# A second chunk of an output projection as seven half-wide products, with the pairs' sums formed earlier

## The chip, the core and the metric

The kernel runs on one core of a Trainium2 chip. The metric is the device time of one launch in microseconds, as the median of several runs.

## What is computed

One layer on x of 512 positions by 2048 channels. The part that the change touches is the merge of four branch outputs under sigmoid gates, and the projection of the merged result by `w_o`:

```python
h = rms_norm(x, norm_mix_pre)
merged = jax.nn.sigmoid(h @ w_gate[0] + b_gate[0]) * y_a
merged = merged + jax.nn.sigmoid(h @ w_gate[1] + b_gate[1]) * y_b
merged = merged + jax.nn.sigmoid(h @ w_gate[2] + b_gate[2]) * y_c
merged = merged + jax.nn.sigmoid(h @ w_gate[3] + b_gate[3]) * y_d
x = x + rms_norm(merged @ w_o, norm_mix_post)
h2 = rms_norm(x, norm_ffn_pre)
gu = h2 @ w_ffn_in
x = x + rms_norm((silu(gu[..., :D_FF]) * gu[..., D_FF:]) @ w_ffn_out, norm_ffn_post)
```

Before it stand the input projection and the four mixers (spatial gating, windowed attention, trailing means, a causal convolution).

## The kernel before

Activations lie with channels on the 128 partitions and the 512 positions along the free axis, so x is 16 tiles of 128x512. Every fp32 product is made of three fp16 matmuls (high by high, high by low, low by high). So every weight block goes through a **high** half on ScalarE (`hi(u)`, line 669, fp32 to fp16 with a scale) and a **low** half on VectorE (`lo(u)`, line 1189, the rest). A weight block of 128x1024 is a unit. Units are numbered in the order of use, and the semaphores `hi_ready`, `lo_ready` and `unit_done` count them. The fp16 halves lie in a ring of four slots, so `hi(u)` also waits until TensorE is done with unit u-4. The fp32 blocks arrive by DMA from the SyncE queue into eight staging slots, and each load waits for the block that had its slot.

A **chunk** is 256 output channels by all 2048 input channels. There are two ways to compute it:

- **Plain**: four units, two output tiles of 16 x 3 = 48 matmuls, each 512 columns wide (lines 2048 to 2050), 96 matmuls in all.
- **Strassen form** (`strassen`): seven units of 8 x 3 = 24 matmuls, each 256 columns wide (lines 2055 to 2057), 168 in all. The seven products need four sums of the weight quarters (`make_s3`, `make_s2`, `make_s1`, `make_s4`, lines 1206 to 1222, on VectorE), four sums of the activation halves in `tset`, and at the end the combination of the products in PSUM: ScalarE copies a bank three times (`keep_product`, line 892) and VectorE adds (`c22_c21`, lines 1227 and 1228; `c12_c11`, line 1232). TensorE may begin the seventh product, u+6, only after the first addition of `c22_c21`, since that frees its PSUM bank (`c_read`).

The **gates** are the stage before the projection: for each output pair jj of 0 to 7 and each of the four branches j a gate chunk and then a short branch product. 30 of these 32 gate chunks are in Strassen form. After the fourth branch (j = 3) the pair's merged result is complete in the fp32 tile `acc`. In the next gate (jj + 1, j = 0) it is split: `merged_high` on ScalarE (line 884) and `merged_low` on VectorE (line 1580) write the fp16 set `merged`. The branch product of j = 3 is the shortest: 6 matmuls, against 24 for the others.

The program of each engine is written out by hand and runs in that order. In a gate VectorE does: `lo(u+4)`, `lo(u+5)`, `make_s4`, for j = 0 `merged_low`, `lo(u+6)`, `make_s3` of the following gate, `lo(u+7)`, `c22_c21`, a scaling, `lo(u+8)`, `lo(u+9)`, `make_s2`, `c12_c11`, a scaling, `make_s1`, `lo(u+10)`, `lo(u+11)`, `merge` (lines 1561, 1569).

The **projection** takes chunks 0 and 1 of `w_o` plain and chunks 2 to 7 in Strassen form. The latter need the activation sums of the merged pairs, eight of them, in `tset`. `m_sums(i)` forms them on VectorE: it adds high and low of `merged` back together (line 1623, 128x1024) into one of three buffers `t_m`, and takes four differences of 128x256 (lines 1238 to 1244). ScalarE then writes the high half (`t_high_merged`, line 922) and VectorE the low half (`m_t_low`, line 1248). Sums 0 to 2 are formed in the gates jj = 3, 4, 5 at j = 1, in the place after `lo(u+10)`; sums 3 to 7 are formed while the two plain chunks run. `tset` holds the sums of h until the last gate's fifth product. TensorE waits for all eight low halves before chunk 2. The first plain tile (`first_o_tile`) takes the merged pairs one by one, and waits for each pair's low half (`m_lo`); the last pair has 42 matmuls of the tile before it. GpSimd adds up the squares of the outputs in `std` (line 642), for the norm; ScalarE makes them with a copy of each output tile (`norm_tile`, lines 935 and 936).

Of the kernel before, what the change touches and what calls it, by code (L numbers as in the profile page):

```python
# [70 lines left out]
BRANCHES = (3, 1, 0, 2)  # L71
PLAIN_G, PLAIN_O, PLAIN_FFN = 2, 2, 4
PIECES = (8, 7, 7)
# [130 lines left out]
def block_program(nc, x, w_in, w_gate, w_branch, w_c, w_o, w_ffn_in, w_ffn_out, vecs_d, rows_d, ws_d,  # L204
                  out, x2_spill, t_spill, y_spill):
    with ExitStack() as ctx:
        def sb(name, shape, dt):
            return ctx.enter_context(nc.sbuf_tensor(name, shape, dt))
# [20 lines left out]
        rinv_sb = sb("rinv_sb", [P, S], F32)  # L229
        std = sb("std", [P, S], F32)  # L230
        lnstat = sb("lnstat", [P, NB, 6], F32)
# [35 lines left out]
        acc = view(region_f, E + 6 * S, 2 * S, F32, "p (t s) -> p t s", t=2)  # L267
        t_m = [view(region_f, i, 2 * S, F32, "p (q s) -> p q s", q=4) for i in (E, E + 2 * S, E + 4 * S)]
        wq_e = view(region_f, E, K2 // 2, F16, "p (u l n) -> p u l n", u=4, l=2)
# [131 lines left out]
        def _(sp):  # L401
# [50 lines left out]
            for c in range(PAIRS):  # L452
                if c == PLAIN_O:
                    sp.wait_ge(unit_done, U_O)
                    for r in range(2):
                        sp.dma_start(res[:, 8 * r:8 * r + 8, :], x[:, 8 * r:8 * r + 8, :]).then_inc(res_landed[r], 16)
                if c >= PAIRS - 4:
                    load(q, w_ffn_in[c - PAIRS + 4])
                    q += 1
                for i in range(4):  # L460
                    load(q + i, w_o[4 * c + i])
                q += 4
# [112 lines left out]
        def _(pool):  # L575
# [43 lines left out]
            for phase in range(2):  # L619
# [10 lines left out]
                if phase == 0:  # L630
                    pool.wait_ge(m_lo, KT)
                else:
                    pool.wait_ge(sum_ready, 2)
# [19 lines left out]
        def _(act):  # L653
# [240 lines left out]
            def gate(jj, j):  # L894
                b, (u, cs) = BRANCHES[j], gate_at(jj, j)
                col = V_BG + b * KT + 2 * jj
                if jj == 0:
                    tasks(2 * (N_IN + j))
                keep_product(u, cs, 1)
                hi(u + 4)  # L900
                hi(u + 5)
                keep_product(u + 2, cs, 0)
                if j == 0:
                    merged_high(jj - 1)
                hi(u + 6)
                hi(u + 7)
                keep_product(u + 4, cs, 2)
                hi(u + 8)
                hi(u + 9)
                act.wait_ge(gate_scaled, 2 * cs + 1)  # L910
                nc.scalar.activation(cb[:, 1, :], cb[:, 1, :], ACT.Sigmoid, bias=vecs[:, col + 1:col + 2]).then_inc(sig_ready, 1)
                hi(u + 10)
                act.wait_ge(gate_scaled, 2 * cs + 2)
                nc.scalar.activation(cb[:, 0, :], cb[:, 0, :], ACT.Sigmoid, bias=vecs[:, col:col + 1]).then_inc(sig_ready, 1)
                hi(u + 11)

            for jj in range(PAIRS):
                for j in range(0 if jj else PLAIN_G, 4):
                    gate(jj, j)
            def t_high_merged(i):  # L920
                act.wait_ge(t_made, KP + i + 1)
                nc.scalar.activation(tset[:, :, i, 0, :], t_m[i % 3], ACT.Copy).then_inc(t_hi, 1)

            act.wait_ge(unit_done, DONE[U_O - 4])
            for i in range(3):
                t_high_merged(i)
            merged_high(PAIRS - 1)

# [11 lines left out]
            load_sqrt_table()  # L940
            t_high_merged(3)
            u = U_O
            hi(u + 4)
            t_high_merged(4)
            hi(u + 5)
            norm_tile(u + 1, mix, V_POST, 0, 0)
            t_high_merged(5)
            hi(u + 6)
            t_high_merged(6)
            hi(u + 7)  # L950
            norm_tile(u + 3, mix, V_POST, 1, 0)
            t_high_merged(7)
            hi(u + 8)
            hi(u + 9)
            norm_tile(u + 5, mix, V_POST, 2, 1)
            hi(u + 10)
            act.wait_ge(osq_used, 2 * PLAIN_O - 1)
            keep_product(O_UNIT[PLAIN_O], CS_O, 1)
            hi(u + 11)
            norm_tile(u + 7, mix, V_POST, 3, 1)  # L960
            act.wait_ge(m_lo, KT)
# [213 lines left out]
        def _(dve):  # L1175
# [70 lines left out]
            def t_low(i, t, done):  # L1246
                dve.wait_ge(t_hi, done)
                V.tensor_tensor(tset[:, :, i, 1, :], t, tset[:, :, i, 0, :], ALU.subtract).then_inc(t_lo, 1)
# [368 lines left out]
            def m_sums(i):  # L1617

                t = t_m[i % 3]
                dve.wait_ge(m_lo, 2 * i + 2)  # L1620
                if i >= 3:
                    dve.wait_ge(t_lo, KP + i - 2)
                V.tensor_tensor(t.rearrange("p (h r) s -> p h r s", h=2), merged[:, :, :, i, 0, :], merged[:, :, :, i, 1, :],
                                ALU.add).then_inc(dve_step, 1)
                dve.wait_ge(dve_step, step.up())
                sum_halves(t)

            def m_t_low(i):
                t_low(i, t_m[i % 3], KP + i + 1)

# [4 lines left out]
            def gate(jj, j):  # L1635
# [7 lines left out]
                if j == 0:  # L1643
                    merged_low(jj - 1)
                lo(u + 6)
                if following:
# [9 lines left out]
                if following:  # L1656
                    make_s2(*following)
                c12_c11(u, cs)
                scale_gate(0, 3 * cs + 3)
                if following:  # L1660
                    make_s1(*following)
                lo(u + 10)
                if j == 1 and 3 <= jj < 6:
                    m_sums(jj - 3)
                lo(u + 11)
# [6 lines left out]
            merged_low(PAIRS - 1)  # L1672
            m_t_low(0)
            m_sums(3)
            m_t_low(1)
            m_sums(4)
            m_t_low(2)
            lo(U_O + 4)
            m_sums(5)
            m_t_low(3)  # L1680
            lo(U_O + 5)
            m_sums(6)
            m_t_low(4)
            lo(U_O + 6)
            m_sums(7)
            m_t_low(5)
            lo(U_O + 7)
            u = O_UNIT[PLAIN_O]
            make_s3(u, CS_O)
            m_t_low(6)  # L1690
            lo(u)
            m_t_low(7)
            lo(u + 1)
# [346 lines left out]
        def _(pe):  # L2040
# [246 lines left out]

            def strassen(s, u, cs, first=False, units=0, chunks=0, turn=None):

# [4 lines left out]
                product(u, Q1, lambda i: s[:, 1, 0, i], True)  # L2294
                pe.wait_ge(lo_ready, at(u + 2, units, turn))
                if not first:
                    pe.wait_ge(c_read, at(3 * cs - 1, 3 * chunks, turn))
# [69 lines left out]
            for c in range(PLAIN_O):  # L2367
# [7 lines left out]
                plain_tile(u + 2, 1, merged, wq)  # L2375
            pe.wait_ge(t_lo, 2 * KP)
            for c in range(PLAIN_O, PAIRS):
                strassen(merged, O_UNIT[c], CS_O + c - PLAIN_O)
            keep_clock(8)
# [195 lines left out]
```

## Time and profile before

| | |
|---|---|
| median of 3 runs | 2442.09 us (2441.65 to 2443.48) |
| the profiled execution, its own time | 2441.22 us |
| its span, first to last instruction | 2439.4 us |
| TensorE busy | 2420.3 us, 99% |
| VectorE busy | 2114.5 us, 87% |
| ScalarE busy | 1188.4 us, 49% |
| GpSimd busy | 117.2 us, 5% |
| mean granted clock of TensorE | 0.998 of full |

The profiled execution has 1.8 us around its span, and its time lies 0.87 us below the median. In the profile PE is TensorE, PEld its weight loads, DVE is VectorE, ACT ScalarE, POOL GpSimd, SPq the queue of SyncE.

How to read the rows of the next section. A row of the **timeline** has the start in us from the span's start, the busy time in us, engine, line, operation, what it writes and reads, its shape and how many instructions are merged in it. A bracket at its end gives the idle time of the engine before it and what released it. Matmuls are pipelined: a 512-wide one shows 0.38 us busy while the next starts 0.216 us after it, so distances of starts count. VectorE's instructions overlap in the same way by some 0.08 us. A row of the **windows** gives a stretch, its length, and then for PE, PEld, DVE, ACT and POOL the busy us and the number of instructions, then the granted clock as a share of full, the DMA share and GB/s. A row of the **waits** gives who waited, for whom, the sum in us, how many times, and the longest.

### The profile page before, as it was taken

Reading aid. Unit: us, or ns where it says so; the run is one execution under the profiler, and the core shown is the slowest. Engines: PE = TensorE matmul, PEld = TensorE weight load, DVE = VectorE, ACT = ScalarE, POOL = GpSimd, SP = SyncE. Lnnn points to the kernel's source line nnn. Section 1 sums busy time; section 2 is a strip of 40 time slices with the busy share of each in tenths; the row PEclk is TensorE's granted clock in tenths of the full one; section 3 lists DMA queues with packets and bytes.
Section 4 is the critical chain, followed back from the end, with each engine's and each line's share of the span. In section 5 each row is a group of like instructions: output and inputs, shape, how many; then the busy total and the mean of one; then the engine's idle time right before and its main releaser. Section 6 shows DMA issues by size and latency. Waiting matters only on the chain.

```text
span 2439.4 us, 46238 instructions
## 1 busy us (share of the span) xinstructions
PE 2420.3 (99%) x19615; PEld 1907.9 (78%) x19615; DVE 2114.5 (87%) x2304; ACT 1188.4 (49%) x1437; POOL 117.2 (5%) x91
## 2 busy tenths in 40 slices
PE   9999999999999999999999999999999999999998
PEld 5444458888888888768648888888888888888887
DVE  7996888888888888798898999999999998877776
ACT  5235544444444444556565545555555554444443
POOL 0000120000000000011410000000000000000011
PEclk9999999999999999999999999999999999999999
DMA  6222323333233233334333333333333346433336
GB/s 261 104 104 95 139 79 122 108 116 112 106 122 106 107 123 109 145 138 143 109 130 113 138 135 115 138 132 118 138 130 120 138 152 253 142 120 125 133 114 250
DMA packets 98363, 322.15 MB, mean 132 GB/s; under 512 B 9632, under 2 KB 26400, under 8 KB 96800
## 3 DMA queue, kind: packets, MB, share of 16 engines
q1 hardware_dynamic: 98208, 320.00, 37.0%
q8 instruction: 107, 1.75, 0.3%
q14 instruction: 48, 0.39, 0.0%
HBM read 296.37 MB, written 23.59 MB: 131 GB/s over the span
## 4 chain that ended last, share of the span: by engine, by line
PE 85%; DVE 10%; issue 2%; ACT 2%; DMA 1%; POOL 0%; SPq 0%; DVEq 0%; ACTq 0%; POOLq 0%
PE psum L2055 17%; PE psum L2057 17%; PE psum L2056 17%; PE psum L2048 6%; PE psum L2050 6%; PE psum L2049 6%; PE psum L2405 5%; PE psum L2407 5%; PE psum L2406 5%; DVE wq L1189 2%; DVE region_f L1420 1%; DVE region_f L1748 1%; DVE work L1561 0%; DMA region_f<-x_t 0%; DVE stage L1212 0%
## 5 line engine op out<-in xcount | busy, mean ns | idle before, releaser
L669 ACT ACTIVATE wq<-stage 128x1024 f16<-128x1024 f32 (+1 forms) x764 | 783.6, 1030 | 680.8 <-DVE stage L1212 281.9
L1189 DVE SCALAR_TENSOR_TENSOR wq<-stage,wq 128x1024 f16<-128x1024 f32 (+1 forms) x764 | 909.6, 1200 | 221.4 <-ACT wq L669 216.3
L2055 PE MATMUL psum<-region_t,wq 128*128 128x256 f16 x2432 | 662.9, 273 | 0.0
L2056 PE MATMUL psum<-region_t,wq 128*128 128x256 f16 x2432 | 662.9, 273 | 0.0
L2057 PE MATMUL psum<-region_t,wq 128*128 128x256 f16 x2432 | 662.9, 273 | 0.0
L2055 PE MATMUL psum<-region_f,wq 128*128 128x256 f16 x1824 | 497.2, 273 | 1.6 <-DVE work L1227 1.3
L2057 PE MATMUL psum<-region_f,wq 128*128 128x256 f16 x1824 | 497.2, 273 | 0.0
L2056 PE MATMUL psum<-region_f,wq 128*128 128x256 f16 x1824 | 497.2, 273 | 0.0
L2056 PEld LDWEIGHTS psum<-region_t,wq 128*128 128x128 f16 x2432 | 238.0, 98 | 27.6
L2055 PEld LDWEIGHTS psum<-region_t,wq 128*128 128x128 f16 x2432 | 238.0, 98 | 27.5
L2057 PEld LDWEIGHTS psum<-region_t,wq 128*128 128x128 f16 x2432 | 238.0, 98 | 27.5
L2048 PE MATMUL psum<-region_f,wq 128*128 128x512 f16 x656 | 249.2, 380 | 1.0 <-DVE wq L1189 0.9
L2049 PE MATMUL psum<-region_f,wq 128*128 128x512 f16 x656 | 249.1, 380 | 0.0
L2050 PE MATMUL psum<-region_f,wq 128*128 128x512 f16 x656 | 248.9, 379 | 0.0
L2405 PE MATMUL psum<-region_f,wq 128*128 128x256 f16 x873 | 238.0, 273 | 1.3 <-DVE wq L1189 1.3
L2406 PE MATMUL psum<-region_f,wq 128*128 128x256 f16 x873 | 238.0, 273 | 0.0
L2407 PE MATMUL psum<-region_f,wq 128*128 128x256 f16 x873 | 238.0, 273 | 0.0
L892 ACT ACTIVATE work<-psum 128x256 f32<-128x256 f32 x228 | 87.2, 383 | 300.0 <-PE psum L2057 263.2
L2055 PEld LDWEIGHTS psum<-region_f,wq 128*128 128x128 f16 x1824 | 178.4, 98 | 27.7 <-DVE wq L1189 3.1
L2056 PEld LDWEIGHTS psum<-region_f,wq 128*128 128x128 f16 x1824 | 178.4, 98 | 23.9
L2057 PEld LDWEIGHTS psum<-region_f,wq 128*128 128x128 f16 x1824 | 178.4, 98 | 20.6
L1206 DVE TENSOR_TENSOR stage<-stage 128x1024 f32<-128x1024 f32 (+1 forms) x100 | 119.6, 1196 | 6.3 <-DMA stage<-w_ffn_out_chunks 6.3
(285 smaller groups left out, 2917.1 us busy)
## 6 DMA issues: line engine op xcount, KB each, us to landing
stage<-w_ffn_in_chunks SPq DMA_DIRECT2D x176, 512.0 KB, 4.1
stage<-w_gate_chunks SPq DMA_DIRECT2D x128, 512.0 KB, 4.2
stage<-w_ffn_out_chunks SPq DMA_DIRECT2D x64, 448.0 KB, 3.6
stage<-w_in_chunks SPq DMA_DIRECT2D x52, 512.0 KB, 5.6
stage<-w_o_chunks SPq DMA_DIRECT2D x32, 512.0 KB, 4.2
stage<-w_ffn_out_chunks SPq DMA_DIRECT2D x32, 512.0 KB, 3.7
stage<-w_branch_chunks SPq DMA_DIRECT2D x24, 512.0 KB, 3.5
t_spill<-region_f SPq DMA_DIRECT2D x22, 512.0 KB, 3.2
```

The lines of the kernel that those rows point to most:

```text
L669: nc.scalar.activation(dst, stage[:, SLOT[q], 0:UNIT_W[u]], ACT.Copy, scale=WSCALE).then_inc(hi_ready, 1)
L1189: V.scalar_tensor_tensor(out=slot[:, 1, 0:w], in0=stage[:, SLOT[q], 0:w], scalar=WSCALE, in1=slot[:, 0, 0:w], op0=ALU.mult, op1=ALU.subtra ...
L1206: V.tensor_tensor(c, a, c, ALU.subtract).then_inc(sums_made, 1)
L2048: mm(to, w[:, 0, w_at:w_at + P], x_hi, start=start, stop=False)
L2049: mm(to, w[:, 0, w_at:w_at + P], x_lo, start=False, stop=False)
L2050: return mm(to, w[:, 1, w_at:w_at + P], x_hi, start=False, stop=stop)
L2055: mm(to, w[:, 0, w_at:w_at + P], x[:, 0, :], start=start, stop=False, skip_group_check=True)
L2056: mm(to, w[:, 0, w_at:w_at + P], x[:, 1, :], start=False, stop=False, skip_group_check=True)
L2057: return mm(to, w[:, 1, w_at:w_at + P], x[:, 0, :], start=False, stop=stop, skip_group_check=True)
L2405: mm(to, w[:, 0, i * P:i * P + P], xi[:, 0, :], start=first and i == 0, stop=False, skip_group_check=True)
L2406: mm(to, w[:, 0, i * P:i * P + P], xi[:, 1, :], start=False, stop=False, skip_group_check=True)
L2407: done = mm(to, w[:, 1, i * P:i * P + P], xi[:, 0, :], start=False, stop=last and i == n - 1, skip_group_check=True)
```

## The change

`PLAIN_O` goes from 2 to 1: chunk 1 of `w_o` is computed in Strassen form. `m_sums` no longer adds the fp16 halves back together; it takes its four differences straight from the fp32 tile `acc`, so it must run before `acc` is overwritten: in gate jj, j = 0, after `merged_low`, for each of jj = 1 to 7, and once after the last gate. The sums then need eight places instead of three: `std` becomes a part of a larger tile `extra` (16 KB a partition), and the space comes from the DMA scratch, set to 1024. Three high halves and one low half move into the last gate. The waits of TensorE for the eight low halves and of GpSimd before it clears `std` move along.

```diff
-PLAIN_G, PLAIN_O, PLAIN_FFN = 2, 2, 4
+PLAIN_G, PLAIN_O, PLAIN_FFN = 2, 1, 4
-        std = sb("std", [P, S], F32)
+        extra = sb("extra", [P, 8 * S], F32)
+        std = extra[:, 7 * S:8 * S]
-        t_m = [view(region_f, i, 2 * S, F32, "p (q s) -> p q s", q=4) for i in (E, E + 2 * S, E + 4 * S)]
+        t_m = [view(region, i, 2 * S, F32, "p (q s) -> p q s", q=4)
+               for region, i in ((extra, 6 * S), (region_f, E), (region_f, E + 2 * S), (region_f, E + 4 * S),
+                                 (extra, 0), (extra, 2 * S), (extra, 4 * S), (region_f, E + 6 * S))]
@@ GpSimd, before it clears std @@
                     pool.wait_ge(m_lo, KT)
+                    pool.wait_ge(t_lo, KP + 1)
@@ ScalarE, gate @@
                 keep_product(u + 4, cs, 2)
+                last = jj == PAIRS - 1 and j == 3
                 hi(u + 8)
+                if last:
+                    t_high_merged(0)
+                    t_high_merged(1)
                 hi(u + 9)
...
                 hi(u + 10)
+                if last:
+                    t_high_merged(2)
@@ ScalarE, after the gates @@
-            act.wait_ge(unit_done, DONE[U_O - 4])
-            for i in range(3):
+            t_high_merged(3)
+            merged_high(PAIRS - 1)
+            for i in range(4, 8):
                 t_high_merged(i)
-            merged_high(PAIRS - 1)
...
+            u, v = U_O, O_UNIT[PLAIN_O]
+            hi(v)
             norm_tile(u + 1, mix, V_POST, 0, 0)
+            hi(v + 1)
+            hi(v + 2)
+            hi(v + 3)
             norm_tile(u + 3, mix, V_POST, 1, 0)
             act.wait_ge(osq_used, 2 * PLAIN_O - 1)
+            keep_product(v, CS_O, 1)
@@ VectorE, m_sums @@
-                t = t_m[i % 3]
+                a0, a1, a2, a3 = (acc[:, q % 2, q // 2 * HS:q // 2 * HS + HS] for q in range(4))
+                t0, t1, t2, t3 = (t_m[i][:, q, :] for q in (0, 2, 1, 3))
                 dve.wait_ge(m_lo, 2 * i + 2)
-                V.tensor_tensor(t.rearrange("p (h r) s -> p h r s", h=2), merged[:, :, :, i, 0, :], merged[:, :, :, i, 1, :],
-                                ALU.add).then_inc(dve_step, 1)
+                V.tensor_tensor(t2, a0, a2, ALU.subtract).then_inc(dve_step, 1)
                 dve.wait_ge(dve_step, step.up())
-                sum_halves(t)
+                V.tensor_tensor(t0, a1, a0, ALU.subtract).then_inc(dve_step, 1)
+                step.up()
+                V.tensor_tensor(t1, a1, t2, ALU.subtract).then_inc(dve_step, 1)
+                dve.wait_ge(dve_step, step.up())
+                V.tensor_tensor(t3, a3, t1, ALU.subtract).then_inc(t_made, 1)
@@ VectorE, gate @@
                 if j == 0:
                     merged_low(jj - 1)
+                    m_sums(jj - 1)
                 lo(u + 6)
...
                 if following:
                     make_s2(*following)
+                else:
+                    m_t_low(0)
                 c12_c11(u, cs)
...
-                if j == 1 and 3 <= jj < 6:
-                    m_sums(jj - 3)
@@ VectorE, after the gates @@
             merged_low(PAIRS - 1)
-            m_t_low(0)
-            m_sums(3)
...
+            m_sums(PAIRS - 1)
+            for i in range(1, 5):
+                m_t_low(i)
             u = O_UNIT[PLAIN_O]
             make_s3(u, CS_O)
+            m_t_low(5)
             m_t_low(6)
+            m_t_low(7)
             lo(u)
-            m_t_low(7)
             lo(u + 1)
             make_s2(u, CS_O)
             make_s1(u, CS_O)
@@ TensorE, strassen @@
                 pe.wait_ge(lo_ready, at(u + 2, units, turn))
+                if sums:
+                    pe.wait_ge(t_lo, sums)
@@ the program @@
-    nc = bacc.Bacc("TRN2", target_bir_lowering=False, num_devices=1)
+    nc = bacc.Bacc("TRN2", target_bir_lowering=False, num_devices=1, dynamic_dma_scratch_size=1024)
```

The SyncE queue keeps its order: the fetch of x for the residual still stands ahead of the loads of chunk 2.

## Rows read from the trace of the kernel before

**Rows 1.** The page, busy time of each engine and its share of the span.

```profile
PE 2420.3 (99%) x19615; PEld 1907.9 (78%) x19615; DVE 2114.5 (87%) x2304; ACT 1188.4 (49%) x1437; POOL 117.2 (5%) x91
```

**Rows 2.** The waits of TensorE over the whole span, one row.

```profile
PE psum L2055 <- DVE work L1227: 1.3, 7, 0.2
```

**Rows 3.** Windows: gate jj = 6, j = 0, and the gate after it.

```profile
938.36:962.24 23.88, 23.69 (x194) 18.73 (x193) 23.60 (x27) 13.35 (x17) 0.00 (x0) 1.00 0.32 111
962.24:985.70 23.46, 23.46 (x193) 18.77 (x192) 18.41 (x20) 10.72 (x13) 0.00 (x0) 1.00 0.31 112
```

**Rows 4.** Timeline of TensorE at the seventh product of that j = 0 gate.

```profile
953.98 0.27 PE L2057 MATMUL psum<-region_f,wq 128*128 128x256 f16 x1
954.43 0.27 PE L2055 MATMUL psum<-region_f,wq 128*128 128x256 f16 x1 [0.19 <-DVE work L1227]
```

**Rows 5.** Timeline of VectorE in that gate, from merged_low to c22_c21.

```profile
949.25 1.28 DVE L1580 TENSOR_TENSOR region_f<-region_f 128x512 f16<-128x512 f32 x2
950.46 1.23 DVE L1189 SCALAR_TENSOR_TENSOR wq<-stage,wq 128x1024 f16<-128x1024 f32 x1
951.60 1.22 DVE L1206 TENSOR_TENSOR stage<-stage 128x1024 f32<-128x1024 f32 x1
...
953.87 0.42 DVE L1227 TENSOR_TENSOR work<-psum,work 128x256 f32<-128x256 f32 x1
954.20 0.41 DVE L1228 TENSOR_TENSOR work<-psum,work 128x256 f32<-128x256 f32 x1
```

**Rows 6.** Timeline of VectorE, differences of m_sums(3), then a low half.

```profile
1039.45 0.42 DVE L1238 TENSOR_TENSOR region_f<-region_f 128x256 f32<-128x256 f32 x1
1039.91 0.42 DVE L1240 TENSOR_TENSOR region_f<-region_f 128x256 f32<-128x256 f32 x1
...
1041.18 1.22 DVE L1248 TENSOR_TENSOR region_t<-region_f,region_t 128x1024 f16<-128x1024 f32 x1
```

**Rows 7.** Timeline of TensorE: first and last plain matmul, first of chunk 2.

```profile
1028.90 0.38 PE L2048 MATMUL psum<-region_f,wq 128*128 128x512 f16 x1
...
1070.49 0.38 PE L2050 MATMUL psum<-region_f,wq 128*128 128x512 f16 x1
1071.12 0.28 PE L2055 MATMUL psum<-region_f,wq 128*128 128x256 f16 x1 [0.26 <-DVE region_t L1248]
```

**Rows 8.** Windows: chunk 2, nearly all of its 168 matmuls.

```profile
1071.20:1089.40 18.20, 18.20 (x168) 16.32 (x169) 17.22 (x16) 10.03 (x14) 1.76 (x1) 1.00 0.33 116
```

**Rows 9.** Timeline of ScalarE from the last gate's third product copy on.

```profile
1022.57 0.38 ACT L892 ACTIVATE work<-psum 128x256 f32<-128x256 f32 x1 [2.14 <-PE psum L2057]
1022.85 1.05 ACT L669 ACTIVATE wq<-stage 128x1024 f16<-128x1024 f32 x1
...
1029.89 1.04 ACT L669 ACTIVATE wq<-stage 128x1024 f16<-128x1024 f32 x1
1030.84 2.93 ACT L922 ACTIVATE region_t<-region_f 128x1024 f16<-128x1024 f32 x3
```

**Rows 10.** Timeline of VectorE in the last gate and behind it.

```profile
1026.34 1.23 DVE L1189 SCALAR_TENSOR_TENSOR wq<-stage,wq 128x1024 f16<-128x1024 f32 x1 [0.64 <-ACT wq L669]
1027.81 0.69 DVE L1232 TENSOR_TENSOR work<-psum,work 128x512 f32<-128x512 f32 x1 [0.24 <-PE psum L2057]
...
1035.66 1.29 DVE L1580 TENSOR_TENSOR region_f<-region_f 128x512 f16<-128x512 f32 x2 [0.76 <-ACT region_f L884]
```

**Rows 11.** Timeline, all engines: GpSimd's first sum of squares, and VectorE beside it.

```profile
1048.22 1.87 POOL L642 TENSOR_TENSOR std<-std,work 128x512 f32<-128x512 f32 x1 [10.68 <-ACT work L935]
...
1049.00 1.38 DVE L1238 TENSOR_TENSOR region_f<-region_f 128x256 f32<-128x256 f32 x1
```

**Rows 12.** Timeline of TensorE at its two longest idle times after the projection.

```profile
1203.06 0.39 PE L2048 MATMUL psum<-region_f 128*128 128x512 f16 x1 [1.97 <-DVE region_f L1748]
...
1224.38 0.39 PE L2048 MATMUL psum<-region_f 128*128 128x512 f16 x1 [1.30 <-DVE region_f L1748]
```

**Rows 13.** Windows: the stretch just behind the first of them.

```profile
1203.70:1207.10 3.40, 3.40 (x10) 1.18 (x9) 3.29 (x3) 0.95 (x2) 3.24 (x3) 0.51 0.79 266
```

More of the change, by code:

```diff
@@ L452, in _ @@
             for c in range(PAIRS):
-                if c == PLAIN_O:
+                if c == 2:
                     sp.wait_ge(unit_done, U_O)
@@ L915, in gate, with t_high_merged @@
                 hi(u + 11)
+            def t_high_merged(i):
+                act.wait_ge(t_made, KP + i + 1)
+                nc.scalar.activation(by_half(tset[:, :, i, 0, :]), by_tile(t_m[i]), ACT.Copy).then_inc(t_hi, 1)
             for jj in range(PAIRS):
@@ L919, in _ @@
                     gate(jj, j)
-            def t_high_merged(i):
-                act.wait_ge(t_made, KP + i + 1)
-                nc.scalar.activation(tset[:, :, i, 0, :], t_m[i % 3], ACT.Copy).then_inc(t_hi, 1)
-            act.wait_ge(unit_done, DONE[U_O - 4])
-            for i in range(3):
+            t_high_merged(3)
+            merged_high(PAIRS - 1)
+            for i in range(4, 8):
                 t_high_merged(i)
-            merged_high(PAIRS - 1)
             def norm_tile(u, dst, gain, j, sums):
@@ L940, in _ @@
             load_sqrt_table()
[L941 to L945, printed above, removed]
+            u, v = U_O, O_UNIT[PLAIN_O]
+            hi(v)
             norm_tile(u + 1, mix, V_POST, 0, 0)
[L947 to L950, printed above, removed]
+            hi(v + 1)
+            hi(v + 2)
+            hi(v + 3)
             norm_tile(u + 3, mix, V_POST, 1, 0)
[L952 to L956, printed above, removed]
             act.wait_ge(osq_used, 2 * PLAIN_O - 1)
-            keep_product(O_UNIT[PLAIN_O], CS_O, 1)
-            hi(u + 11)
-            norm_tile(u + 7, mix, V_POST, 3, 1)
+            keep_product(v, CS_O, 1)
             act.wait_ge(m_lo, KT)
@@ L1617, in m_sums @@
             def m_sums(i):
-                t = t_m[i % 3]
+                a0, a1, a2, a3 = (acc[:, q % 2, q // 2 * HS:q // 2 * HS + HS] for q in range(4))
+                t0, t1, t2, t3 = (t_m[i][:, q, :] for q in (0, 2, 1, 3))
                 dve.wait_ge(m_lo, 2 * i + 2)
-                if i >= 3:
-                    dve.wait_ge(t_lo, KP + i - 2)
-                V.tensor_tensor(t.rearrange("p (h r) s -> p h r s", h=2), merged[:, :, :, i, 0, :], merged[:, :, :, i, 1, :],
-                                ALU.add).then_inc(dve_step, 1)
+                V.tensor_tensor(t2, a0, a2, ALU.subtract).then_inc(dve_step, 1)
                 dve.wait_ge(dve_step, step.up())
-                sum_halves(t)
+                V.tensor_tensor(t0, a1, a0, ALU.subtract).then_inc(dve_step, 1)
[3 more added lines that the diff above has]
+                V.tensor_tensor(t3, a3, t1, ALU.subtract).then_inc(t_made, 1)
             def m_t_low(i):
-                t_low(i, t_m[i % 3], KP + i + 1)
+                dve.wait_ge(t_hi, KP + i + 1)
+                V.tensor_tensor(by_half(tset[:, :, i, 1, :]), by_tile(t_m[i]), by_half(tset[:, :, i, 0, :]),
+                                ALU.subtract).then_inc(t_lo, 1)
             def scale_gate(t, made):
@@ L1672, in _ @@
             merged_low(PAIRS - 1)
-            m_t_low(0)
-            m_sums(3)
[L1675 to L1687, printed above, removed]
+            m_sums(PAIRS - 1)
+            for i in range(1, 5):
+                m_t_low(i)
             u = O_UNIT[PLAIN_O]
             make_s3(u, CS_O)
+            m_t_low(5)
             m_t_low(6)
+            m_t_low(7)
             lo(u)
-            m_t_low(7)
             lo(u + 1)
@@ L2286, in product, with strassen @@
                 last.then_inc(unit_done, 1)
-            def strassen(s, u, cs, first=False, units=0, chunks=0, turn=None):
+            def strassen(s, u, cs, first=False, units=0, chunks=0, turn=None, sums=None):
                 pe.wait_ge(lo_ready, at(u + 1, units, turn))
@@ L2375, in _ @@
                 plain_tile(u + 2, 1, merged, wq)
-            pe.wait_ge(t_lo, 2 * KP)
             for c in range(PLAIN_O, PAIRS):
-                strassen(merged, O_UNIT[c], CS_O + c - PLAIN_O)
+                strassen(merged, O_UNIT[c], CS_O + c - PLAIN_O, sums=2 * KP if c == PLAIN_O else None)
             keep_clock(8)
```

## The prediction

> **What bounds the kernel now.** I read the page first. TensorE is busy for 2420.3 of 2439.4 us [rows 1], so the time falls only by work taken from TensorE, and it rises by any wait that is put ahead of it. The page doesn't say which waits TensorE has already. The list of its waits does, and one entry of it lies in the gates: seven waits for line 1227, the first addition of `c22_c21`, 0.2 us each [rows 2]. Seven is the number of gates with j = 0 and jj from 1 to 7, and that is where the timeline puts them. In the gate jj = 6, j = 0 the sixth product's last matmul starts at 953.98 and the seventh product at 954.43, where the distance inside a product is 0.11 [rows 4]. So 0.35 us are lost there, and the other six show the same distance. VectorE is the reason: the addition starts at 953.87 and is 0.42 long, so it ends at 954.29, 0.14 before TensorE goes on [rows 4, 5]. The windows show why it comes so late just here. In this gate VectorE is busy 23.60 of 23.88 us, in the next one 18.41 of 23.46 [rows 3]. The branch product before a j = 0 gate has only 6 matmuls, so TensorE arrives early, and the gate carries `merged_low` on top. **In the j = 0 gates VectorE is the bound already, and in the others it has 5 us of room.** That is what the change must be judged by.
>
> **The gates: the sums moved to j = 0.** The change puts `m_sums` after `merged_low` and before `lo(u+6)`, `make_s3`, `lo(u+7)` and `c22_c21`. All of these stand behind it on VectorE's in-order program, with no idle time between 949.25 and 954.29 [rows 5], and TensorE stands behind the last. What it costs: a difference of 128x256 followed by one that waits for it takes 0.46 from start to start (1039.45 to 1039.91) [rows 6]; followed by one that doesn't wait, 0.33 (953.87 to 954.20) [rows 5]. The new `m_sums` has two waits inside and one ahead of it. So it is 0.46 + 0.34 + 0.46 + 0.35 = 1.61, and 0.12 for the wait on `merged_low`, which had cost none (a dependent instruction starts 0.04 after the end of the one before it, a free one 0.08 before): **1.73 us a gate**. None of it is covered, since the queue had no gap and TensorE already waits. It is paid in seven gates: 7 x 1.73 = **12.1 us**. After each of them TensorE is later by the same amount as VectorE, so nothing is caught up: the room of the next gates is room behind TensorE.
>
> The Trainium skill, page "VectorE: DVE Perf Modes", section "Rules for kernel authors", says that one should minimize the count of chained operations and not their semaphores, as the flush behind each operation is paid anyway. The rows here differ, 0.46 with the wait and 0.33 without. By the page a sum would be 4 x 0.46 + 0.12 = 1.96 and the seven 13.7 us; the sum above keeps the rows.
>
> What is removed in the gates is worth nothing. The three old `m_sums` stood at j = 1, where no wait of TensorE is listed [rows 2] and VectorE has 5 us of room [rows 3]. Their place was free, and the new place is not.
>
> The **last gate** gets three high halves and one low half. ScalarE ran `hi(u+8)` from 1022.85 for 1.05; two high halves of 0.95 each (three took 2.93) [rows 9] put `hi(u+9)` at 1025.7, its end at 1026.8, and VectorE's `lo(u+9)` at 1026.8 instead of 1026.34 [rows 10]. Then `m_t_low(0)` stands ahead of `c12_c11` and takes 1.14 (the distance of two free instructions of 128x1024, 950.46 to 951.60) [rows 5], so `c12_c11` starts at 1029.1 instead of 1027.81 [rows 10]: 1.3 later. Behind it is one dependent chain: scaling, sigmoid, `hi(u+11)`, `lo(u+11)`, `merge`, `merged_high`, `merged_low`. The last low half ends at 1035.66 + 1.29 + 1.3 = 1038.25 [rows 10]. TensorE wants it 42 matmuls after 1028.90, and a plain matmul is (1070.49 - 1028.90 - 0.32 of small gaps) / 191 = 0.216, so at 1037.96 [rows 7]. That is 0.3 late, with 0.14 from semaphore to start **0.4 us**.
>
> **The projection.** Before, from the first plain matmul to chunk 2 were 1071.12 - 1028.90 = 42.22 us [rows 7]. A plain chunk without gaps is 96 x 0.2158 = 20.72; a Strassen chunk is 168 matmuls in 18.20, or with the edges 168 x 0.1092 = 18.35 [rows 8]. The sum of the two is 39.07, so the stage can give **3.15 us** at most: 2.37 by fewer column passes and 0.78 of gaps that the two plain chunks had, 0.41 of them at the very end, waiting for the last low half [rows 7]. The change has to fit the preparation beside one plain chunk where it had two. VectorE after 1038.25: `m_sums(7)` 1.7, four low halves and `make_s3` 5 x 1.14, three low halves 3.4, then `lo(v)` may start at 1049.1. GpSimd's addition of squares fell on a VectorE instruction and made it 1.38 long where it is 0.42 otherwise [rows 11, 6]; one such collision falls in this stretch too, so `lo(v)` starts at 1050.0 and ends at 1051.25. TensorE wants it when chunk 0 ends, at 1049.6 + 0.4 = 1050.05, so it waits **1.3 us**. Next is `keep_product(v)`, which now stands on ScalarE behind `hi(v+2)`, `hi(v+3)` and `norm_tile`: `lo(v+1)` ends at 1052.4, `make_s2` 1053.65, `make_s1` 1054.9, `hi(v+3)` 1056.0, the two outputs of `norm_tile` about 1.1, the copy 0.38 [rows 9] to 1057.4. The third product wants it at 1051.4 + 5.25 = 1056.65: **0.9 us**. Net for the projection: -3.15 + 0.4 + 1.3 + 0.9 = **-0.5 us**. The bounds: -3.15 if every one of the three arrives in time; +1.5 if two further collisions of 0.95 fall on this chain and nothing absorbs them.
>
> Edits at nothing: the wait of GpSimd for `t_lo` (the low half that it waits for ends at 1029.2, and `m_lo`, for which it waits already, at 1038.25); the eight places; the DMA scratch, since all DMAs of the kernel stand in the queue of SyncE. The loads keep their order. If one of the sum buffers or loads were late, TensorE would show waits with other releasers.
>
> **The sum.** 2441.22 of the profiled execution + 12.1 - 0.5 = 2452.8. That execution lies 0.87 below the median, so the median after should be 2453.7; I take **2453.8**.
>
> **The rivals.**
>
> *A, the forecast (0.47):* seven longer waits and the projection between its bounds, 2451.1 to 2455.7.
>
> *B, the clock falls too (0.38).* TensorE's idle time in each of the seven gates would go from 0.19 to 0.19 + 1.73 = 1.92 by the view's count [rows 4]. After an idle time of 1.97 at 1203.06 the granted clock was 0.51 for the next 3.40 us, the level of 1.2 GHz, with 10 matmuls where 15.8 fit [rows 12, 13]; that cost 1.7 us. After the one of 1.30 nothing of the kind followed [rows 12]. The new idle times are close to the first. For: their length. Against: what stood before 1203 was a stretch with several idle times, and here every gap stands in dense work. Each fall adds 1.7: one to four give 2455.5 to 2460.6, all seven 2465.7.
>
> *C, the sums are covered (0.10), the other side.* If `m_sums` cost TensorE nothing, because VectorE had slack that the overlapping records hide, only the projection would count: 2442.09 - 3.15 to +1.5, so 2439 to 2443.6. It decides as soon as VectorE has 1.4 us of room ahead of `c22_c21`. Against it stand the wait list and 23.60 of 23.88 busy us [rows 2, 3].
>
> *D, the projection eats more than its bound (0.05).* A load of chunk 1 or 2 comes late behind the fetch of x, several us once: 2456 to 2460.
>
> **How the numbers follow.** The range 2450.0 to 2461.0 holds A, D and B up to four falls; left out are B with five or more (0.10) and C (0.10). About 0.2% of the time, 4.9 us, is what a measurement of this kernel can tell from no change, so "same" is 2437.2 to 2447.0. All of C but a little lies there. Faster by more than 0.2% would need 4.9 us, more than the stage can give: 0.02. Same 0.09, slower 0.89.
>
> **What would show it.** In the profile after: TensorE's waits for the first addition of `c22_c21`, still seven, 1.9 us each and about 13.5 in sum instead of 1.3. In a j = 0 gate the four differences between `merged_low` and `lo(u+6)`, 1.73 from the one's end to the other's start, and the period of a jj 92.3 instead of 90.5. In the projection a wait for `m_lo` of a few tenths, one for `lo(v)` of about 1, one for the copy of the first product of about 0.9, and 41.7 us from the first plain matmul to chunk 2. Granted clock at full in the gates under A, falls to 0.5 just behind the waits under B. The prediction is wrong if the seven waits stay at 0.2.

## The result and the profile after

The changed kernel takes **2453.38 us** as the median of 6 runs (2452.65 to 2455.19), against 2441.69 us (2441.32 to 2443.48, 6 runs) before: 11.7 us more, a ratio of 1.0048 with a 95% interval of 1.0038 to 1.0059. The profiled execution took 2453.17 us with a span of 2451.4. The forecast was 2453.8, 11.7 above the 2442.09 that was known then.

First the page of the changed kernel, busy time by engine. TensorE's falls by 5.3 us against [rows 1], and the span still grows by 12.0: there is less work and more waiting.

```profile
PE 2415.0 (99%) x19687; PEld 1913.0 (78%) x19687; DVE 2113.7 (86%) x2306; ACT 1192.8 (49%) x1443; POOL 116.7 (5%) x91
```

TensorE's waits, changed kernel, four rows of the list. The line numbers have moved: 1226 is the first addition of `c22_c21` (1227 before), 1188 is `lo`, 896 is `keep_product`, 1741 a step behind the projection (1748 before).

```profile
PE psum L2048 <- DVE work L1226: 13.2, 7, 1.9
PE psum L2041 <- DVE region_f L1741: 7.2, 5, 2.0
...
PE psum L2048 <- DVE wq L1188: 1.2, 1, 1.2
...
PE psum L2048 <- ACT work L896: 0.8, 1, 0.8
```

The first row answers to [rows 2]: the same seven waits, 13.2 us where it was 1.3. The timeline of TensorE at the same place as [rows 4], the seventh product of the gate jj = 6, j = 0:

```profile
964.18 0.27 PE L2050 MATMUL psum<-region_f,wq 128*128 128x256 f16 x1
966.35 0.27 PE L2048 MATMUL psum<-region_f,wq 128*128 128x256 f16 x1 [1.89 <-DVE work L1226]
```

From 0.45 to 2.17 from start to start, where 0.11 is the distance without a wait: the loss goes from 0.35 to 2.05, so **1.70 us more**, and each of the seven has 2.05 or 2.06. VectorE in that gate, with the four differences new in the row (compare [rows 5]):

```profile
959.47 1.28 DVE L1579 TENSOR_TENSOR region_f<-region_f 128x512 f16<-128x512 f32 x2
960.78 0.42 DVE L1621 TENSOR_TENSOR extra<-region_f 128x256 f32<-128x256 f32 x1
961.24 0.42 DVE L1623 TENSOR_TENSOR extra<-region_f 128x256 f32<-128x256 f32 x1
961.59 0.42 DVE L1625 TENSOR_TENSOR extra<-region_f,extra 128x256 f32<-128x256 f32 x1
962.04 0.42 DVE L1627 TENSOR_TENSOR extra<-region_f,extra 128x256 f32<-128x256 f32 x1
962.38 1.22 DVE L1188 SCALAR_TENSOR_TENSOR wq<-stage,wq 128x1024 f16<-128x1024 f32 x1
963.51 1.22 DVE L1205 TENSOR_TENSOR stage<-stage 128x1024 f32<-128x1024 f32 x1
964.65 1.22 DVE L1188 SCALAR_TENSOR_TENSOR wq<-stage,wq 128x1024 f16<-128x1024 f32 x1
965.79 0.41 DVE L1226 TENSOR_TENSOR work<-psum,work 128x256 f32<-128x256 f32 x1
```

No row has a bracket, so VectorE has no idle time from `merged_low` to the addition. `lo(u+6)` starts 2.91 us after `merged_low`, where it was 1.21 in [rows 5]. Everything behind it keeps its distances. The starts are 0.46, 0.35, 0.45, 0.34 apart: 0.46 behind a wait, 0.34 without one.

The projection. Timeline of TensorE, changed kernel: the first plain matmul, the last pair of the first tile, the start of chunk 1, its third product (answers to [rows 7]).

```profile
1040.82 0.38 PE L2041 MATMUL psum<-region_f,wq 128*128 128x512 f16 x1
...
1050.16 0.39 PE L2041 MATMUL psum<-region_f,wq 128*128 128x512 f16 x1
...
1063.16 0.28 PE L2048 MATMUL psum<-region_f,wq 128*128 128x256 f16 x1 [1.17 <-DVE wq L1188]
...
1069.33 0.27 PE L2048 MATMUL psum<-region_t,wq 128*128 128x256 f16 x1 [0.76 <-ACT work L896]
```

The stage begins 11.92 us later than before (1040.82 against 1028.90): that is the gates' whole share, 7 x 1.70. Against the pitches inside a product, three starts are late: 1050.16 by 0.27, 1063.16 by 1.33, 1069.33 by 0.92. The projection's last product ends 11.30 us later than before, so the stage gives back 0.62. Behind it 0.7 us come on top, up to the end of the span.

These 0.7 us don't lie in the stage that follows at once, the norm. The wait list shows 7.2 us for line 1741 where the kernel before had 4.4 for the same line (1748):

```profile
PE psum L2048 <- DVE region_f L1748: 4.4, 4, 2.0
```

But the kernel before had the half clock of [rows 13] and one more such stretch there (1186.67 to 1190.09), and this one has none. From the first plain matmul to the end of the last long wait the two kernels are still 0.61 apart (1224.38 - 1028.90 against 1235.69 - 1040.82), so the two forms of loss are of one size. Of the 0.7 us behind that, 0.4 is one more wait of TensorE for a low half, at 2066.84; the rest isn't explained, and single executions of one kernel differ by as much. Timeline of TensorE at that stage's waits, changed kernel (compare [rows 12]), and the window behind the first:

```profile
1214.36 0.39 PE L2041 MATMUL psum<-region_f 128*128 128x512 f16 x1 [1.96 <-DVE region_f L1741]
...
1235.69 0.39 PE L2041 MATMUL psum<-region_f 128*128 128x512 f16 x1 [1.31 <-DVE region_f L1741]
```

```profile
1214.36:1217.77 3.41, 3.41 (x16) 1.58 (x17) 3.31 (x3) 1.59 (x3) 3.25 (x3) 1.00 0.92 308
```

It is the same wait as that of 1.97 in [rows 12], as long, and here the granted clock stayed at full behind it.

VectorE behind the last gate, changed kernel, with the row of GpSimd's addition: the last pair's low halves, `make_s3` beside GpSimd's addition, the last low half of the sums, `lo(v)` and `lo(v+1)`.

```profile
1048.81 1.29 DVE L1579 TENSOR_TENSOR region_f<-region_f 128x512 f16<-128x512 f32 x2 [0.77 <-ACT region_f L888]
...
1056.10 1.38 POOL L646 TENSOR_TENSOR extra<-extra,work 128x512 f32<-128x512 f32 x1 [5.41 <-ACT work L945]
1056.27 2.29 DVE L1205 TENSOR_TENSOR stage<-stage 128x1024 f32<-128x1024 f32 x1
...
1060.76 1.21 DVE L1631 TENSOR_TENSOR region_t<-region_f,region_t 128x1024 f16<-128x1024 f32 x1
1061.89 2.35 DVE L1188 SCALAR_TENSOR_TENSOR wq<-stage,wq 128x1024 f16<-128x1024 f32 x2
```

### The profile page after: what moved, and what is told of

Same layout as the page of the kernel before. It is cut to its first block, busy times and chain, and to the rows that moved or that the text cites. A ratio compares the mean times of both kernels' runs of the same rounds, so it can differ in the third digit from the quotient of the medians.

```text
span 2451.4 us, 46400 instructions
## 1 busy us (share of the span) xinstructions
PE 2415.0 (99%) x19687; PEld 1913.0 (78%) x19687; DVE 2113.7 (86%) x2306; ACT 1192.8 (49%) x1443; POOL 116.7 (5%) x91
## 4 chain that ended last, share of the span: by engine, by line
PE 88%; DVE 7%; ACT 2%; issue 1%; DMA 1%; POOL 0%; SPq 0%; DVEq 0%; ACTq 0%; POOLq 0%
PE psum L2048 19%; PE psum L2050 18%; PE psum L2049 18%; PE psum L2041 6%; PE psum L2043 6%; PE psum L2042 6%; PE psum L2399 5%; PE psum L2401 5%; PE psum L2400 5%; DVE wq L1188 1%; DMA stage<-w_ffn_out_chunks 1%; DVE region_f L1419 1%; DVE region_f L1741 1%; DVE stage L1205 0%; DMA region_f<-x_t 0%
## 5 line engine op out<-in xcount | busy, mean ns | idle before, releaser
L2048 PE MATMUL psum<-region_t,wq 128*128 128x256 f16 x2464 | 671.6, 273 | 0.8 <-ACT work L896 0.8
L2049 PE MATMUL psum<-region_t,wq 128*128 128x256 f16 x2464 | 671.6, 273 | 0.0
L2050 PE MATMUL psum<-region_t,wq 128*128 128x256 f16 x2464 | 671.6, 273 | 0.0
L2048 PE MATMUL psum<-region_f,wq 128*128 128x256 f16 x1848 | 503.7, 273 | 14.4 <-DVE work L1226 13.2
L2048 PEld LDWEIGHTS psum<-region_t,wq 128*128 128x128 f16 x2464 | 241.1, 98 | 28.9 <-DVE wq L1188 1.0
L2050 PEld LDWEIGHTS psum<-region_t,wq 128*128 128x128 f16 x2464 | 241.1, 98 | 27.9
L2049 PEld LDWEIGHTS psum<-region_t,wq 128*128 128x128 f16 x2464 | 241.1, 98 | 27.9
L2041 PE MATMUL psum<-region_f,wq 128*128 128x512 f16 x624 | 236.5, 379 | 1.5 <-DVE wq L1188 1.4
L2042 PE MATMUL psum<-region_f,wq 128*128 128x512 f16 x624 | 236.5, 379 | 0.0
L2043 PE MATMUL psum<-region_f,wq 128*128 128x512 f16 x624 | 236.5, 379 | 0.0
L2048 PEld LDWEIGHTS psum<-region_f,wq 128*128 128x128 f16 x1848 | 180.8, 98 | 40.8 <-DVE wq L1188 16.7
L2049 PEld LDWEIGHTS psum<-region_f,wq 128*128 128x128 f16 x1848 | 180.8, 98 | 24.1
L2050 PEld LDWEIGHTS psum<-region_f,wq 128*128 128x128 f16 x1848 | 180.8, 98 | 20.9
```

The source lines that it names most:

```text
L2041: mm(to, w[:, 0, w_at:w_at + P], x_hi, start=start, stop=False)
L2042: mm(to, w[:, 0, w_at:w_at + P], x_lo, start=False, stop=False)
L2043: return mm(to, w[:, 1, w_at:w_at + P], x_hi, start=False, stop=stop)
L2048: mm(to, w[:, 0, w_at:w_at + P], x[:, 0, :], start=start, stop=False, skip_group_check=True)
L2049: mm(to, w[:, 0, w_at:w_at + P], x[:, 1, :], start=False, stop=False, skip_group_check=True)
L2050: return mm(to, w[:, 1, w_at:w_at + P], x[:, 0, :], start=False, stop=stop, skip_group_check=True)
```

## The experiments

Theory A is that of the prediction: in the j = 0 gates VectorE's time ahead of `c22_c21` passes one to one to TensorE. Its rivals are that the loss came from another part of the change, that VectorE's load costs wherever it stands, and that the clock has a share. The medians of the kernel before in these comparisons were 2441.73 to 2441.78 us.

### One thing moved in the changed kernel

Run `e1_sums_behind`:

```diff
                     merged_low(jj - 1)
-                    m_sums(jj - 1)
                 lo(u + 6)
...
                 lo(u + 10)
+                if j == 0:
+                    m_sums(jj - 1)
                 lo(u + 11)
@@ merge, j = 0 @@
                     dve.wait_ge(m_lo, 2 * jj)
+                    dve.wait_ge(t_made, KP + jj)
```

> The changed kernel with one thing moved: in the j = 0 gates the four differences of the pairs' sums stand behind lo(u+10), where VectorE waits 1.1 us for ScalarE anyway, and no longer ahead of lo(u+6) (and the merge of that gate waits for them, since it overwrites what they read). Theory A (the place costs, 1.70 us in each of seven gates): the seven waits of TensorE for the first addition of c22_c21 fall back from 1.9 to 0.2 us each, and the time falls by 7 x 1.70 = 11.9 us, from 2453.4 to 2441.5. Rival (the sums cost wherever they stand, since VectorE has no real room; or the loss came from the larger tile or the DMA scratch): the waits go elsewhere and the time stays above 2450.

Measured 2441.26 us (2440.86 to 2442.81), ratio to the kernel before 0.9999 (0.9989 to 1.0009). The waits of TensorE in this kernel, one row, and VectorE at the new place:

```profile
PE psum L2050 <- DVE work L1226: 1.3, 7, 0.2
```

```profile
961.07 1.22 DVE L1188 SCALAR_TENSOR_TENSOR wq<-stage,wq 128x1024 f16<-128x1024 f32 x1
962.21 0.41 DVE L1622 TENSOR_TENSOR extra<-region_f 128x256 f32<-128x256 f32 x1
...
963.79 1.22 DVE L1188 SCALAR_TENSOR_TENSOR wq<-stage,wq 128x1024 f16<-128x1024 f32 x1
```

The seven waits are back at 1.3 us and the time is 12.1 us lower than that of the changed kernel. The same four differences now take the 1.1 us of idle time between `lo(u+10)` and `lo(u+11)` and 0.5 us more, for which nothing waited. So the place costs, and not the sums, the larger tile or the DMA scratch: all of these are still in this kernel.

### The sums alone, at j = 0 and at j = 1

Run `e2_sums_alone` is the kernel before, with four differences of the same shapes and waits written to `std`, which is unused there:

```diff
+            def extra_sums():
+                a0, a1, a2, a3 = (acc[:, q % 2, q // 2 * HS:q // 2 * HS + HS] for q in range(4))
+                s0, s1 = std[:, 0:HS], std[:, HS:S]
+                V.tensor_tensor(s0, a0, a2, ALU.subtract).then_inc(dve_step, 1)
+                dve.wait_ge(dve_step, step.up())
+                V.tensor_tensor(s1, a1, a0, ALU.subtract).then_inc(dve_step, 1)
...
                 if j == 0:
                     merged_low(jj - 1)
+                    dve.wait_ge(m_lo, 2 * jj)
+                    extra_sums()
```

> The kernel before, with nothing of the change but four differences of 128x256 with the same waits, written to std, in the seven j = 0 gates between merged_low and lo(u+6). Work is added, none is left out. Theory A: the seven waits grow to 1.9 us each and the time by 11.9 us, to 2453.6. Rival (the loss comes from other parts of the change): under 3 us more than before.

Measured 2453.59 us (2452.96 to 2454.76), ratio 1.005 (1.0033 to 1.0067). And run `e3_sums_at_j1`, with `if j == 1 and jj: extra_sums()` in the same place of the gate instead (the wait for `merged_low` is left out, since that ended a gate earlier):

> As e2_sums_alone, but the same four differences stand ahead of lo(u+6) in the seven gates j = 1 instead of j = 0. Theory A (5 us of room there): nothing, 2441.5 to 2442.5, no new wait of TensorE. Rival (each addition to VectorE costs, whatever the gate): again 11 to 12 us more.

Measured 2441.68 us (2440.94 to 2442.94), ratio 1.0001 (0.9991 to 1.0011). The row of TensorE's waits in the first of the two, then in the second:

```profile
PE psum L2070 <- DVE work L1227: 13.3, 7, 1.9
```

```profile
PE psum L2070 <- DVE work L1227: 1.3, 7, 0.2
```

The same 28 instructions cost 11.8 us in one kind of gate and nothing in the other. Nothing else of the change is needed for the loss, and the load on VectorE as such isn't the cause.

### More of them: the clock

Run `e4_sums_twice`, against the one with the sums alone at j = 0:

```diff
                     extra_sums()
+                    dve.wait_ge(dve_step, step.now())
+                    extra_sums()
```

> As e2_sums_alone, with the four differences twice, so that TensorE idles about 3.5 us in each of the seven gates. Theory A alone (time on VectorE passes through one to one, clock untouched): 1.70 + 1.73 = 3.4 us a gate, 24 us more than before, 2465.8. Theory B (a long idle time takes the granted clock to half for 3.4 us): up to 1.7 us more for each gate behind which it falls, up to 2477, and the clock record shows stretches at 0.5 in the gates.

Measured 2478.03 us (2476.95 to 2479.44), ratio 1.0151 (1.0134 to 1.0168): 36.3 us over the kernel before, where the time on VectorE alone accounts for 24. The profiled execution was at half clock behind each of the seven long waits. The first one, timeline of TensorE and then the window behind it:

```profile
414.83 0.35 PE L2072 MATMUL psum<-region_f,wq 128*128 128x256 f16 x1 [3.61 <-DVE work L1227]
414.97 0.42 PE L2073 MATMUL psum<-region_f,wq 128*128 128x256 f16 x1
415.18 0.42 PE L2074 MATMUL psum<-region_f,wq 128*128 128x256 f16 x1
...
418.34 0.27 PE L2074 MATMUL psum<-region_f,wq 128*128 128x256 f16 x1
```

```profile
414.83:418.24 3.41, 3.41 (x17) 2.43 (x18) 3.34 (x5) 0.72 (x1) 0.00 (x0) 0.51 0.81 322
```

Matmuls of 256 columns stand 0.21 apart instead of 0.109, and the granted clock is 0.51 (the 1.2 GHz level). From 414.83 to 418.34 are 17 distances, which take 3.52 us where they take 1.86 at full clock: 1.7 us lost, and 7 x 1.7 = 11.9 with the 24 gives 35.9 of the 36.3 measured. Mechanism B exists, then, and is as large as the prediction took it. It didn't occur in the gates of the changed kernel's profiled execution. I tried a length between, run `e9_six_differences`, again against the one with the sums alone at j = 0:

```diff
                 V.tensor_tensor(s1, a3, s0, ALU.subtract).then_inc(dve_step, 1)
+                dve.wait_ge(dve_step, step.up())
+                V.tensor_tensor(s0, a0, a2, ALU.subtract).then_inc(dve_step, 1)
+                dve.wait_ge(dve_step, step.up())
+                V.tensor_tensor(s1, a1, a0, ALU.subtract).then_inc(dve_step, 1)
                 step.up()
```

> As e2_sums_alone with six differences instead of four, the last two behind a wait each, so that TensorE idles about 2.8 us in each of the seven gates: between the 1.9 us of e2_sums_alone, behind which the granted clock stayed at full in all seven gates, and the 3.6 us of e4_sums_twice, behind which it fell in all seven. Work is added, none is left out. Theory A alone: 2 x 0.46 more a gate, 2453.6 + 6.4 = 2460.0. Theory B: 1.7 us more for each gate behind which the clock falls; if it falls in all seven, 2472.

Measured 2468.47 us (2467.14 to 2469.59), ratio 1.0111 (1.0094 to 1.0128). That lies between the two numbers of the expectation, and the profiled execution shows why: the granted clock fell behind four of the seven waits. 2460.0 + 4 x 1.7 = 2466.8, and that execution took 2467.14. The three others took 2467.53 to 2469.59 at mean granted clocks of 0.996, 0.995 and 0.995 where the profiled one had 0.997, which fits one to three falls more, in the gates or elsewhere; only the profiled execution shows where they stood. Its wait row, four of its seven starts behind a wait, and the windows behind the first two of these:

```profile
PE psum L2074 <- DVE work L1227: 20.1, 7, 3.2
```

```profile
508.65 0.27 PE L2074 MATMUL psum<-region_f,wq 128*128 128x256 f16 x1 [3.17 <-DVE work L1227]
...
601.83 0.27 PE L2074 MATMUL psum<-region_f,wq 128*128 128x256 f16 x1 [2.81 <-DVE work L1227]
...
696.66 0.27 PE L2074 MATMUL psum<-region_f,wq 128*128 128x256 f16 x1 [2.82 <-DVE work L1227]
...
791.51 0.27 PE L2074 MATMUL psum<-region_f,wq 128*128 128x256 f16 x1 [2.81 <-DVE work L1227]
```

```profile
508.65:512.06 3.41, 3.40 (x28) 2.73 (x29) 3.34 (x5) 0.72 (x1) 0.00 (x0) 1.00 0.83 334
601.83:605.24 3.41, 3.41 (x19) 2.49 (x20) 3.34 (x5) 0.72 (x1) 0.00 (x0) 0.58 0.82 324
```

Six of the waits are of 2.8 us and one of 3.17. The clock fell behind four of the six, and it stayed at full behind the longest, so the length alone doesn't decide. The starts also give the price of a fall without any count: 93.18 us from 508.65 to 601.83 with no fall between them, 94.83 and 94.85 for the next two with one in each, so 1.7 us.

### Without waits: does the count cost or the wait?

Run `e5_sums_no_waits`:

```diff
+        extra = sb("extra", [P, 4 * HS], F32)
...
+                for q, (x, y) in enumerate(((a0, a2), (a1, a0), (a1, a2), (a3, a1))):
+                    V.tensor_tensor(extra[:, q * HS:q * HS + HS], x, y, ALU.subtract).then_inc(dve_step, 1)
+                    step.up()
```

> As e2_sums_alone, but the four differences are independent of each other and of merged_low, wait for nothing and are written to four places of a tile of their own (the DMA scratch at 1024 makes the room). Work is added, none is left out. By the rows (0.33 to 0.34 from start to start without a wait, 0.46 with one): 4 x 0.34 = 1.36 us a gate, 9.5 us in all, 2451.2. By the rule of the Trainium skill, page VectorE: DVE Perf Modes, section Rules for kernel authors (the count of operations costs, not the waits): as much as with the waits, 11.9 us, 2453.6. If the DMA scratch mattered for itself, waits with a releaser on a DMA would appear.

Measured 2451.75 us (2450.82 to 2452.46), ratio 1.004 (1.0027 to 1.0054): 10.0 us over the kernel before, near the 9.5 by the rows and 1.8 below the version with waits.

```profile
PE psum L2064 <- DVE work L1228: 10.6, 7, 1.5
```

In the profile the sum of the seven waits is 10.6 against 13.3, 0.39 less a gate: three waits taken away at 0.12 to 0.13 each. That is 2.7 us in seven gates, of which 1.8 arrive in the time; where the rest goes wasn't followed. The count of operations makes most of the cost, but a wait between two dependent operations isn't free here.

### The rest of the change, and a version that beats both

Three steps were added one after the other to the kernel with the sums moved. First the copy of the first product ahead of `norm_tile` (run `e6_copy_first`):

```diff
             hi(v + 2)
+            act.wait_ge(osq_used, 2 * PLAIN_O - 1)
+            keep_product(v, CS_O, 1)
             hi(v + 3)
             norm_tile(u + 3, mix, V_POST, 1, 0)
-            act.wait_ge(osq_used, 2 * PLAIN_O - 1)
-            keep_product(v, CS_O, 1)
```

> e1_sums_behind, and on ScalarE the copy of chunk 1's first product (keep_product(v)) stands behind hi(v+2) instead of behind hi(v+3) and norm_tile. Theory: the wait of TensorE for this copy at the third product (0.92 from start to start in the changed kernel) goes, the waits for lo(v) (1.33) and for the last pair's low half (0.27) stay: 0.9 us less than e1_sums_behind, 2440.4. Rival: lo(v+2) or the second output tile is late next, and gives 0.3 us or more back.

Measured 2440.49 us (2439.98 to 2441.05), ratio 0.9995 (0.9986 to 1.0004), 0.8 us less than with the sums moved alone. So small a step shows in the rows rather than in the time: the wait for the copy is gone from TensorE's list; the start of chunk 1 is late by 1.33 and the last pair by 0.27, as before. Then the order of the low halves (run `e7_low_halves_behind`):

```diff
             make_s3(u, CS_O)
+            lo(u)
             m_t_low(5)
             m_t_low(6)
             m_t_low(7)
-            lo(u)
@@ gate @@
-                else:
-                    m_t_low(0)
                 c12_c11(u, cs)
...
+                if not following:
+                    m_t_low(0)
                 lo(u + 11)
```

> e6_copy_first, and on VectorE lo(v) stands ahead of the last three low halves of the sums, and in the last gate m_t_low(0) behind lo(u+10) instead of ahead of c12_c11. Theory: TensorE finds lo(v) in time (1.33 less) and the last pair's low half too (0.27 less), but VectorE has the same work to do up to lo(v+2), which then comes 0.8 us late: in the sum 0.8 us less than e6_copy_first, 2439.6. Rival (the wait for lo(v) is only moved one to one): 2440.4 as e6_copy_first.

Measured 2439.48 us (2438.7 to 2441.47), ratio 0.9991 (0.9982 to 1.0). Both waits are gone; the third product of chunk 1 now waits for `lo(v+2)` and starts 0.48 late instead of the 0.8 expected. Timeline of TensorE in this kernel, the only late start left in the plain chunk and chunk 1:

```profile
1055.46 0.28 PE L2050 MATMUL psum<-region_t,wq 128*128 128x256 f16 x1 [0.33 <-DVE wq L1188]
```

Last, the waits that the kernel before already had (run `e8_merged_low_behind`):

```diff
                 make_s4(u, cs)
                 if j == 0:
-                    merged_low(jj - 1)
+                    make_s3(*following)
                 lo(u + 6)
-                if following:
+                if following and j:
                     make_s3(*following)
...
                     make_s1(*following)
+                if j == 0:
+                    merged_low(jj - 1)
                 lo(u + 10)
```

> e7_low_halves_behind, and in the j = 0 gates make_s3 stands ahead of lo(u+6) and merged_low behind make_s1, so that nothing but what c22_c21 must follow stands ahead of it. Theory A: the seven waits of 0.35 us that the kernel before had already go as well, 2.4 us less: 2437.2, faster than the kernel before by 4.6 us. Rival: the 1.2 us of merged_low collide behind make_s1 with lo(u+10) and lo(u+11) and the short room there, and TensorE waits for the next gate's units instead.

Measured **2437.07 us** (2436.12 to 2438.0), ratio 0.9981 (0.9972 to 0.999): 4.7 us faster than the kernel before, 16.3 faster than the changed one. The row with seven waits is no longer in TensorE's list. VectorE in the j = 0 gate of this kernel: from `make_s4` (1221) over `make_s3` (1205) and the two low halves straight to the addition. The addition starts 4.63 us behind `make_s4`, where it was 5.76 in the kernel before and 7.47 in the changed one.

```profile
945.68 1.22 DVE L1221 TENSOR_TENSOR stage<-stage 128x1024 f32<-128x1024 f32 x1
946.83 1.22 DVE L1205 TENSOR_TENSOR stage<-stage 128x1024 f32<-128x1024 f32 x1
948.03 2.36 DVE L1188 SCALAR_TENSOR_TENSOR wq<-stage,wq 128x1024 f16<-128x1024 f32 x2
950.31 0.42 DVE L1226 TENSOR_TENSOR work<-psum,work 128x256 f32<-128x256 f32 x1
```

## Why the prediction was right, point by point

- **The gates.** 1.73 us a gate were forecast, 1.70 measured, in all seven; 12.1 against 11.92 in the sum. The reading that decided it was the small one: seven waits of 0.2 us [rows 2] that cost 2.4 us in all, less than anyone would look at. They marked the gates in which VectorE had no room. Moving the sums out, adding them alone, and adding them one gate later all confirm it. One sign was misread by a little: from the end of `merged_low` to the start of `lo(u+6)` are 1.63 us and not 1.73, since `lo(u+6)` started 0.07 ahead of that end before.
- **The three late starts of the projection.** Forecast 0.4, 1.3 and 0.9; measured 0.27, 1.33 and 0.92. The first is short because the last chain slipped by 1.23 and not by 1.3 (1048.81 - 11.92 = 1036.89 against 1035.66 in [rows 10]), and because TensorE went on 0.06 behind the low half's end (1050.10) where 0.14 were reckoned. The collision with GpSimd fell on `make_s3`, 2.29 long instead of 1.22, as assumed. Net -0.62 against -0.5. Each wait was taken away by an edit to the order alone.
- **How close it came** is in part luck. The gates gave 0.2 us less than the sum and the projection 0.1 less, and 0.7 us behind the projection, for which the prediction had no term, made up for it.
- **Rival B** had the mechanism and its size right, and its chance looks too high now: I gave 0.38 to a fall behind idle times of 1.9. In the profiles of the changed kernel and of the kernel with the sums alone at j = 0 there are seven each of 1.9, and none of the fourteen is followed by a fall. The prediction judged by one wait of 1.97 that had a fall behind it [rows 12, 13]. That wait, of 1.96 or 1.97, stands in the profiles of all eleven kernels, and the fall is behind it in four of them; the changed kernel isn't one of these. So a single wait was no basis for the chance, and its length no reason by itself. The 10 matmuls of [rows 13] were misread as well: a window counts those that only reach into it. The 1.7 us hold by half of 3.4. The six executions have a mean granted clock of 0.998 to 1.0 (the two slowest 0.999), and one fall takes 3.41 x 0.5 / 2451 = 0.0007 from that mean. The kernel before, with its two falls around the norm, has 0.998 as well, so none of the six had more than about two falls; where these stood is shown for the profiled one alone, which has none.
- **Rival C** fell with the wait row, **rival D** with the wait list: no wait of the projection has a load as its releaser.
- **The wait between operations.** The price by the rows, 0.33 without and 0.46 with a wait, held in the main (10.0 us for the differences without waits, where the rows gave 9.5, against 11.8 with them). The Trainium skill, page "VectorE: DVE Perf Modes", section "Rules for kernel authors", would have them cost the same; here the measurement decides against it for operations of 128x256 in fp32.
- **The edits at nothing** cost nothing: the kernel with the sums moved still has the larger tile, the eight places and the smaller scratch, and takes 2441.26 us.

## What to carry to other kernels

An engine that is busy for 87% on average can be at 99% in every fourth stage: look for the short waits of the bounding engine that repeat, since they tell where its helper has no room, and price an addition at that place one to one times its number, as long as the stalls stay short. Before work is moved to where its input is fresh, ask for the last place where it may stand; here the same sums cost 12 us in one place of a gate and nothing a few instructions later. When the order is written by hand, put only what the bounding engine's next step needs ahead of the instruction that it waits for.

## What the runs showed of the hardware

In the gates TensorE's granted clock fell to 0.5 (the 1.2 GHz level) behind seven of seven idle times of 3.6 us, behind four of six of 2.8 us but not behind one of 3.2 us, and behind none of fourteen of 1.9 us. Behind the idle time of 1.97 us in the norm it fell in four of eleven profiles. Each fall cost 1.7 us. Between 1.9 and 3.2 us the length of an idle time didn't say whether a fall would follow, and no run here shows what else decides. So a stall of TensorE is priced one to one only as long as it is short: from 4 to 8 added differences VectorE's time doubled, from 11.9 to 24 us, and the loss tripled, from 11.8 to 36.3.
